# Two of seven residual subtractions go from VectorE to GpSimd at the two changes of the resident operand

## The chip, the cores and the metric

The kernel runs on one core of a Trainium2 chip. A core has five engines with a queue of instructions each: TensorE (PE, matrix products; PEld is its load of weights), VectorE (DVE), ScalarE (ACT), GpSimd (POOL) and SyncE (SP, which here only issues transfers). The engines wait for each other on semaphores. The time is device microseconds of one execution of the whole kernel; the figure to be predicted is the median of several.

## The reference: what is computed

One decoder block over 1024 tokens and 16 meta tokens, width 1024. After a norm, one wide projection gives eight matrices of width 1024. Two mixers work on them: a gated linear recurrence (`o`) and a pooling over trailing windows (`mixed`). What matters here is the end:

```python
y_hg = (o * jax.nn.silu(g_hg)) @ w_down_hg
y_pool = (mixed * pool_scale * jax.nn.silu(g_pool)) @ w_down_pool
merged = jax.nn.sigmoid(m_hg) * y_hg + jax.nn.sigmoid(m_pool) * y_pool
z = z + merged @ w_out
return rms_norm(z, final_norm_w)[:, N_META:]
```

All is float32, and the products are needed at nearly that precision.

## The kernel before

All large products are Strassen-Winograd products with seven instead of eight block products. A pair `p` is two blocks of 128 output columns; for each pair TensorE does the products `i` = 0 to 6. Two things are multiplied in each: a block of the weights (streamed, one block a product, held in a ring of four) and one of seven blocks of the activations, which stay in SBUF for many pairs (the resident operand: B11, B21, V6, V5, V7, B22 and V4 in the order of the products). Each factor is split in a high part (ScalarE rounds it to fp32r) and a low part (the float32 value less the high part, also fp32r), and a product is made of three parts of four matmuls of 128 x 512 each: high by high, and the two mixed ones. A new low part of the resident operand is needed in the last of the three parts of its product.

The resident operand is changed twice: ahead of pair 32 (`P_DH`, the first of the four pairs of `w_down_hg`) and ahead of pair 36 (`P_DP`, those of `w_down_pool`). The seven blocks are 128 x 2048 numbers each, high part 8 KB and low part 8 KB a partition. The new values are loaded into staging buffers (`stage`) earlier. As soon as a product of the last old pair has been done, ScalarE may write the high part of its block (`operand_high`, L1357), and after that VectorE the low part (`operand_low`, L2464): one subtraction of 2048 columns with both inputs in SBUF. V5, V6, V7 and V4 are sums of the blocks (L2474 to L2485), also made by VectorE.

Every engine's order is written out by hand. `change(f)` gives VectorE's order at change `f`: low parts of the weights (`ahead(p, i)` makes the one for three products later, L1894), the seven low parts, the adds of the quarters of an output pair (`add_11`, `add_22`, `add_12`; each has one input in PSUM), the four sums of a coming pair's weights, and `use`, which at the second change multiplies finished quarters by a gate (`gated_part`, L2493). `add_22` of a pair also frees the bank in PSUM that the pair's product 6 needs. GpSimd has little to do in this stretch: it issues the stores of gates up to pair 31 (L811), then of the sixteen gated parts of pairs 32 to 35 (L842), each after VectorE or ScalarE has made it, and then the load of the final norm's weights (L861). Its own arithmetic in the kernel is at the start (masks, constants) and single columns of inverse roots.

Of the kernel before, what the change touches and what calls it, by code (L numbers as in the profile page):

```python
# [5 lines left out]
ALU = mybir.AluOpType  # L6
ACT = mybir.ActivationFunctionType
AX = mybir.AxisListType
F32 = mybir.dt.float32
# [74 lines left out]
OUT_SUMS += [(p, s) for p in (OUT + 2, FINAL) for s in (S1, S2, S3, S4)]  # L84
V5_AT, V4_AT, V7_AT, V6_AT = range(4)
SLOT_COMB = {2: V5_AT, 3: V6_AT, 5: V7_AT, 6: V4_AT}
SLOT_BLOCK = {0: (0, 0), 1: (1, 0), 4: (1, 1)}


# [102 lines left out]
def hybrid_block(nc, x, meta, norm_w, wstream, pool_w, b_in, lb_logits, hg_norm_w, pool_scale, final_norm_w, out):  # L192
    names = ExitStack()
    with names:
        sem_names = [
            "params_loaded", "logits_loaded", "norm_row_loaded", "x_loaded0", "x_loaded1", "x_loaded2", "x_loaded3",
            "x_loaded4", "early_loaded", "third_begun0", "third_begun1", "third_made0", "third_made1", "fifth_made",
            "raw_loaded0", "raw_loaded1", "raw_loaded2", "lb_shifted", "lb_exp", "consts_made", "masks_made",
            "masks_spread", "near_spread", "pool_step", "vec_step", "act_step", "bias_made", "lb_made",
            "x_squared", "x_mean", "x_rstd", "h_row", "h_tr", "h_hi", "h_copied", "h_lo", "v5_made", "v5_hi",  # L200
            "v5_lo", "v6_made", "v6_hi", "v6_lo", "v7_made", "v7_hi", "v7_lo", "v4_made", "v4_hi", "v4_lo",
# [4 lines left out]
            "gates_done", "gs_made", "gate_done", "spill_made", "spill_stored0", "spill_stored1", "spill_stored2",  # L206
            "spill_stored3", "window_made", "p_hi", "pooled_done", "pgs_made", "pgate_done", "pw_loaded", "pw_hi", "pw_lo", "mix_mm", "c_made",
            "c_stored0", "c_stored1", "c_stored2", "c_stored3",
            "stage_loaded0", "stage_loaded1", "stage_made", "r_hi", "r_lo",
            "comb_loaded0", "comb_loaded1", "comb_loaded2", "comb_made", "comb_stored0", "comb_stored1", "comb_stored2", "out_loaded0", "out_loaded1", "out_loaded2", "out_loaded3", "out_loaded4", "out_loaded5",  # L210
            "out_loaded6",
            "g_loaded0", "g_loaded1", "part_made", "part_stored0", "part_stored1", "part_stored2", "part_stored3",
# [369 lines left out]
        def _(sp):  # L582
# [47 lines left out]
            def load_merge(u):  # L630

                n, t = QUARTERS[u % 4]
                if u == 0:
                    sp.wait_ge(S["r_lo"], 7 + R_V5 + 1)
                elif u == 1:
                    sp.wait_ge(S["part_made"], 16)
                sp.wait_ge(part_stored[u % 4], 16 * (u // 4 + 1))
                after(sp, S["m_made"], u - 2)
                blk = 2 * (u // 4) + n
                sp.dma_start(sp_in[u % 3][:, :], gate_dram[MP][blk, t]).then_inc(sp_loaded[u % 3], 16)  # L640
                sp.dma_start(pt_in[u % 3][:, :], part_dram[blk, t]).then_inc(sp_loaded[u % 3], 16)
# [58 lines left out]
        def _(pool):  # L700
# [132 lines left out]
            for p in range(P_MM, P_DH):  # L833
                for x in range(4):
                    store_spill(p, x)

            for u in range(16):
                x = u % 4
                n, t = QUARTERS[x]
                pool.wait_ge(S["part_made"], u + 1)  # L840
                after(pool, part_stored[x], 16 * (u // 4))
                pool.dma_start(part_dram[2 * (u // 4) + n, t], zq[x][:, :]).then_inc(part_stored[x], 16)  # L842

            def residual(p, n, t):

# [36 lines left out]
        def _(act):  # L882
# [110 lines left out]
            def last_quarter(p):  # L993

                kind, g = kind_of(p), (p - P_POOL) // 2
                act.wait_ge(S["mm_done"], POS[p, 6] + 1)
                src, dst, b = bank_of(p, 6)[:, :], quarter(p, 1, 0), bias_of(p, 1)
                if kind == "FV":
                    after(act, S["v_tr"], p // 2)
                    if p == 0:  # L1000
                        act.wait_ge(S["sums_made"], len(EARLY_SUMS))
                    ins = leave(dst, src, b, -1.0)
                elif kind in ("QG", "MG"):
                    r = p // 2 - 1
                    act.wait_ge(S["h_row"], CHUNKS + 1)
                    after(act, a_stored[0], 16 * r)
                    leave(dst, src, b, -1.0)
                    act.wait_ge(S["gate_done"], 2 * r + 1)
                    ins = act.activation(gs[:, :], src, ACT.Sigmoid, bias=b, scale=-1.0)
                elif kind == "U":  # L1010
                    if g:
                        act.wait_ge(S["window_made"], 2 * g)
                    else:
                        uu_free(act)
                    ins = leave(dst, src, b, -1.0)
                elif kind == "PG":
                    after(act, c_stored[2], 16 * g)
                    leave(dst, src, b, -1.0)
                    act.wait_ge(S["pgate_done"], 4 * g + 2)
                    ins = act.activation(pgs[1][:, :], src, ACT.Sigmoid, bias=b, scale=-1.0)  # L1020
                elif kind in ("QM", "MM", "MH"):
                    if p == 1:
                        act.wait_ge(S["h_tr"], CHUNKS + 1)
                    elif p == 16:
                        act.wait_ge(S["v_tr"], HEADS)
                    elif p == P_MM:
                        act.wait_ge(S["window_made"], 8)
                    elif p == P_MM + 1:
                        side_area_free(act)
                    else:  # L1030
                        act.wait_ge(spill_stored[3], 16 * STORES_OF[p - 1, 3])
                    ins = act.activation(dst, src, ACT.Sigmoid, bias=b, scale=-1.0)
                elif kind == "DH":
                    if p == P_DH:
                        act.wait_ge(spill_stored[3], 16 * STORES_OF[p - 1, 3])
                    else:
                        act.wait_ge(part_stored[3], 16 * (p - P_DH))
                    ins = leave(dst, src, b, -1.0)
                elif kind == "DP":
                    act.wait_ge(S["r_lo"], 10 if p == P_DP else 14)  # L1040
                    ins = leave(dst, src, b, -1.0)
                else:
                    if p == OUT:
                        act.wait_ge(S["m_made"], 16)
                    else:
                        act.wait_ge(S["sums_made"], sums_before(OUT + 2))
                        act.wait_ge(S["w_lo"], POS[OUT + 1, 0 if p == OUT + 1 else 6] + 1)
                    ins = leave(dst, src, b, -1.0)
                ins.then_inc(S["c21_done"], 1)
# [309 lines left out]
            for p in range(P_MH, LAST):  # L1359
                for i in range(PRODUCTS):  # L1360
                    during(p, i)
                    comb_and_stage(p, i)
                    if p in (P_DH - 1, P_DP - 1) and i in (1, 2, 4, 5):
                        operand_high((p + 1 - P_DH) // 4, i - 1 if i < 3 else i - 2)
                    elif p in (P_DH, P_DP) and i in (1, 2, 3):
                        operand_high((p - P_DH) // 4, i + 3)
                    elif p == P_DH + 1 and i == 4:
                        act.wait_ge(S["r_lo"], 7)
                        load_stage(1, 0)
                    elif p == P_DH + 1 and i == 6:  # L1370
                        load_stage(1, 1)
                    elif p == P_DH + 2 and i in (2, 3):
                        load_stage(1, i)
# [121 lines left out]
        def _(pe):  # L1495
# [31 lines left out]
            def operand_low_ready(p, i):  # L1527
                if p == 0 and i == 0:
                    pe.wait_ge(S["b11_lo"], 4)
                elif p == 0 and i == 1:  # L1530
                    pe.wait_ge(S["h_lo"], 4)
                elif p == 0 and i != 5:
                    pe.wait_ge(S[{2: "v6_lo", 3: "v5_lo", 4: "v7_lo", 6: "v4_lo"}[i]], 2)
                elif p in (P_DH, P_DP, OUT):
                    pe.wait_ge(S["r_lo"], 7 * ((p - P_DH) // 4) + slot_of(p, i) + 1)

            def meta_turn(p):

# [255 lines left out]
        def _(dve):  # L1794
# [136 lines left out]
            def quarter_free(p, x):  # L1931
# [33 lines left out]
                elif kind == "MH" or p == P_DH:  # L1965
                    dve.wait_ge(spill_stored[x], 16 * STORES_OF[p - 1, x])
                elif p == P_DP and x == 0:
                    dve.wait_ge(S["stage_made"], 8)
                    dve.wait_ge(S["r_lo"], 7 + R_V6 + 1)
                elif kind == "DP":  # L1970
                    dve.wait_ge(S["r_lo"], 7 + R_V6 + 1 if p == P_DP else 14)
                elif kind == "DH":
                    dve.wait_ge(part_stored[x], 16 * (p - P_DH))

# [492 lines left out]
            def stage_sum(f, v):  # L2467
# [9 lines left out]
                    dve.wait_ge(stage_loaded[1], 32 * f + 32)  # L2477
                    ins = dve.tensor_tensor(b12[:, :, :], b22[:, :, :], b12[:, :, :], ALU.subtract)
                elif v == R_V6:
                    dve.wait_ge(S["r_lo"], 7 * f + 1)  # L2480
                    ins = dve.scalar_tensor_tensor(b11[:, :, :], v5[:, :, :], -1.0, b22[:, :, :], ALU.mult, ALU.subtract)
                else:
                    dve.wait_ge(S["stage_made"], 4 * f + 3)
                    dve.wait_ge(S["r_lo"], 7 * f + 2)
                    ins = dve.scalar_tensor_tensor(b21[:, :, :], b11[:, :, :], -1.0, b21[:, :, :], ALU.mult, ALU.subtract)  # L2485
                ins.then_inc(S["stage_made"], 1)

# [23 lines left out]
            def change(f):  # L2511
# [25 lines left out]
                operand_low(f, R_V5)  # L2537
                ahead(q, 1)
                use(p, 3)
                operand_low(f, R_V7)  # L2540
                ahead(q, 2)
                operand_low(f, R_B22)
                ahead(q, 3)
                add_11(q)
                add_22(q)
# [280 lines left out]
```

## Time and profile before

| | us |
|---|---|
| median of three runs | 1038.07 (1037.08 to 1038.31) |
| the profiled execution | 1037.68 |
| its span, first to last instruction | 1035.5 |
| TensorE busy in it | 1013.8 |
| VectorE busy | 813.8 |
| ScalarE busy | 510.5 |
| GpSimd busy | 100.3 |

The span is what the profile covers; the execution's own time has 2.2 us more around it. All places below are microseconds from the start of the span. Rows of the timeline have the start, the time taken, engine, line, operation, output and inputs, and how many like it were merged; in brackets the idle time before it and what ended that.

### The profile page before, as it was taken

The numbers are of one execution on the slowest core, as the hardware profiler recorded it, in microseconds if no ns is written. First come the engines' busy times: TensorE is split into PE (matmuls) and PEld (weight loads), VectorE is DVE, ScalarE is ACT, GpSimd is POOL, SyncE is SP. The second block draws the span as 40 slices with busy tenths as digits, with TensorE's granted clock in tenths as the row PEclk, the third lists the DMA queues.
The fourth block names the chain that finished last, engine by engine and source line by source line (L and its number), as shares of the span: only waits on it lengthen the run. The fifth ranks groups of instructions, "written<-read, shape, count | busy, mean of one in ns | idle before, by whom it ended". The sixth has DMA issues, their size and how long they took to land.

```text
span 1035.5 us, 18554 instructions
## 1 busy us (share of the span) xinstructions
PE 1013.8 (98%) x7204; PEld 827.2 (80%) x7204; DVE 813.8 (79%) x1335; ACT 510.5 (49%) x860; POOL 100.3 (10%) x162
## 2 busy tenths in 40 slices
PE   7999999999999999999999999999999999999996
PEld 7767888888878787878888887788887888788885
DVE  7989786869787878787676768776678879988975
ACT  7764636363535453544353534344446436425664
POOL 6200000101010101010101010102110010000130
PEclk9999999999999999999999999999999999999999
DMA  7221111202020202022213121227882384658373
GB/s 279 52 82 63 42 62 30 75 22 83 21 83 22 83 21 74 31 83 72 87 45 103 44 92 59 92 82 259 293 298 97 127 328 144 213 192 322 82 165 122
DMA packets 46854, 117.17 MB, mean 113 GB/s; under 512 B 4880, under 2 KB 13072, under 8 KB 46768
## 3 DMA queue, kind: packets, MB, share of 16 engines
q1 hardware_dynamic: 23680, 70.33, 20.7%
q0 software_dynamic: 8976, 26.26, 8.0%
q10 hardware_dynamic: 14112, 19.41, 5.4%
q8 instruction: 57, 0.93, 0.4%
q14 instruction: 29, 0.24, 0.1%
HBM read 86.62 MB, written 29.36 MB: 112 GB/s over the span
## 4 chain that ended last, share of the span: by engine, by line
PE 81%; DVE 13%; issue 3%; ACT 2%; DMA 1%; POOL 0%; DVEq 0%; SPq 0%; ACTq 0%
PE acc L1618 67%; PE levels L1671 2%; DVE w_lo L1894 1%; PE miscs L1693 1%; PE miscs L1705 1%; PE miscs L1704 1%; DVE r_lo L2464 1%; PE acc L1560 1%; PE miscs L1500 1%; PE levels L1500 1%; DVE att L2051 1%; PE levels L1618 1%; DVE qx L2070 1%; PE miscs L1711 1%; PE miscs L1684 1%
## 5 line engine op out<-in xcount | busy, mean ns | idle before, releaser
L1618 PE MATMUL acc<-r_hi,w_hi 128*128 128x512 f32 x1200 | 331.8, 398 | 4.4 <-ACT second L991 1.7
L1618 PE MATMUL acc<-r_lo,w_hi 128*128 128x512 f32 x1200 | 328.5, 392 | 0.5 <-DVE r_lo L2464 0.4
L1618 PE MATMUL acc<-r_hi,w_lo 128*128 128x512 f32 x1200 | 322.0, 390 | 0.5 <-DVE w_lo L1894 0.5
L1618 PEld LDWEIGHTS acc<-r_lo,w_hi 128*128 128x128 f32 x1200 | 223.1, 188 | 53.6 <-issue 4.9
L1618 PEld LDWEIGHTS acc<-r_hi,w_lo 128*128 128x128 f32 x1200 | 225.1, 188 | 49.1 <-DVE w_lo L1894 1.0
L1618 PEld LDWEIGHTS acc<-r_hi,w_hi 128*128 128x128 f32 x1200 | 218.1, 188 | 52.8 <-ACT second L991 3.1
L901 ACT ACTIVATE w_hi<-sum 128x512 fp32r<-128x512 f32 x164 | 102.8, 627 | 165.5 <-DVE sum L1927 84.4
L1894 DVE TENSOR_TENSOR w_lo<-sum,w_hi 128x512 fp32r<-128x512 f32 x164 | 111.7, 685 | 54.4 <-ACT w_hi L901 54.0
L1894 DVE TENSOR_TENSOR w_lo<-raws,w_hi 128x512 fp32r<-128x512 f32 x120 | 82.0, 685 | 53.0 <-ACT w_hi L901 52.9
L901 ACT ACTIVATE w_hi<-raws 128x512 fp32r<-128x512 f32 x120 | 74.6, 624 | 26.2 <-PE acc L1618 25.0
L991 ACT ACTIVATE second<-acc,bias 128x512 f32<-128x512 f32 x31 | 21.2, 683 | 56.6 <-PE acc L1618 56.5
L795 POOL TENSOR_TENSOR o_rs<-o_ms,minus_half 128x8 f32<-128x8 f32 x8 | 16.0, 2003 | 306.8 <-DVE o_ms L2150 306.8
L991 ACT ACTIVATE first<-acc,bias 128x512 f32<-128x512 f32 x32 | 22.0, 689 | 37.1 <-PE acc L1618 37.1
L991 ACT ACTIVATE fifth<-acc,bias 128x512 f32<-128x512 f32 x31 | 21.3, 686 | 32.3 <-PE acc L1618 32.2
L2464 DVE TENSOR_TENSOR r_lo<-stage,r_hi 128x2048 fp32r<-128x2048 f32 x14 | 32.0, 2284 | 1.1 <-ACT r_hi L1357 1.1
L1929 DVE TENSOR_TENSOR sum<-sum,raws 128x512 f32<-128x512 f32 x38 | 26.3, 692 | 1.3
L1357 ACT ACTIVATE r_hi<-stage 128x2048 fp32r<-128x2048 f32 x14 | 26.8, 1913 | 0.0
L831 POOL DMA_DIRECT2D c_spill<-pg x16 | 8.6, 540 | 179.8 <-DVE pg L2397 179.3
L1925 DVE TENSOR_TENSOR sum<-raws 128x512 f32<-128x512 f32 x38 | 25.9, 683 | 0.0
L1927 DVE TENSOR_TENSOR sum<-sum,raws 128x512 f32<-128x512 f32 x38 | 25.9, 683 | 0.0
L1924 DVE TENSOR_TENSOR sum<-raws 128x512 f32<-128x512 f32 x38 | 25.9, 682 | 0.0
L1705 PE MATMUL miscs<-vv,att 128*128 128x128 f32 x128 | 24.8, 275 | 0.0
(312 smaller groups left out, 1305.8 us busy)
## 6 DMA issues: line engine op xcount, KB each, us to landing
raws<-in_wstream SPq DMA_DIRECT2D x80, 512.0 KB, 3.6
xin<-in_x SPq DMA_DIRECT2D x8, 512.0 KB, 6.5
a_spill<-gt POOLq DMA_DIRECT2D x16, 256.0 KB, 3.5
c_spill<-pg POOLq DMA_DIRECT2D x16, 256.0 KB, 2.7
comb<-in_wstream ACTq DMA_DIRECT2D x8, 512.0 KB, 6.2
comb_spill<-comb ACTq DMA_DIRECT2D x8, 512.0 KB, 4.5
smh_spill<-zq POOLq DMA_DIRECT2D x16, 256.0 KB, 4.3
stage<-a_spill ACTq DMA_DIRECT2D x4, 1024.0 KB, 10.1
```

The source lines that it names most:

```text
L901: act.activation(high_of(o), operand(o), ACT.Copy).then_inc(S["w_hi"], 1)
L991: return act.activation(dst, src, ACT.Identity, bias=b, scale=scale)
L1357: act.activation(r_hi[i][:, :, :], STAGED[i][:, :, :], ACT.Copy).then_inc(S["r_hi"], 1)
L1500: ins = pe.matmul(out_ap, a, b, start=first and n == 0, stop=final and n == 2, skip_group_check=partial)
L1618: ins = pe.matmul(bank[:, :], weights, moving, start=n == 0 and i in (0, 1, y_first), stop=n == 3 * KH - 1, skip_group_check=True)
L1705: ins = pe.matmul(dst, att[:, s], vv[:, s], start=False, stop=True)
L1894: dve.tensor_tensor(low_of(o), operand(o), high_of(o).bitcast(F32), ALU.subtract).then_inc(S["w_lo"], 1)
L1924: dve.tensor_tensor(sums[S1][:, :], a21, a22, ALU.add).then_inc(done, 1)
L1925: dve.tensor_tensor(sums[S3][:, :], a11, a21, ALU.add).then_inc(done, 1)
L1927: dve.tensor_tensor(sums[S2][:, :], sums[S1][:, :], a11, ALU.add).then_inc(done, 1)
L1929: dve.tensor_tensor(sums[S4][:, :], sums[S2][:, :], a12, ALU.add).then_inc(done, 1)
L2464: dve.tensor_tensor(r_lo[i][:, :, :], STAGED[i][:, :, :], r_hi[i][:, :, :].bitcast(F32), ALU.subtract) \
```

## The change

At both changes the low parts of V7 and B22 are subtracted by GpSimd, with the same operands and the same shape, and counted on a semaphore of their own, `r_lo_side`. The other five stay on VectorE, in the order B11, B21, V6, V5, V4, and `LOWERED` gives their place in the count `r_lo`. All who waited for one of the seven now wait on the count that it belongs to. In GpSimd's queue the pair of the first change stands behind the last store of gates, that of the second behind all sixteen stores of the gated parts.

```diff
+LOW_SIDE = (R_V7, R_B22)
+LOW_ORDER = [(f, i) for f in range(2) for i in (R_B11, R_B21, R_V6, R_V5, R_V4)]
+LOWERED = {key: n + 1 for n, key in enumerate(LOW_ORDER)}
...
@@ GpSimd's queue
             for p in range(P_MM, P_DH):
                 for x in range(4):
                     store_spill(p, x)
 
+            def operand_low(f, i):
+
+                pool.wait_ge(S["r_hi"], 7 * f + i + 1)
+                pool.tensor_tensor(r_lo[i][:, :, :], STAGED[i][:, :, :], r_hi[i][:, :, :].bitcast(F32), ALU.subtract) \
+                    .then_inc(S["r_lo_side"], 1)
+
+            operand_low(0, R_V7)
+            operand_low(0, R_B22)
+
             for u in range(16):
...
                 pool.dma_start(part_dram[2 * (u // 4) + n, t], zq[x][:, :]).then_inc(part_stored[x], 16)
+
+            operand_low(1, R_V7)
+            operand_low(1, R_B22)
...
@@ ScalarE: the last quarters of the DP pairs, the reload of staging
-                    act.wait_ge(S["r_lo"], 10 if p == P_DP else 14)
+                    if p == P_DP:
+                        act.wait_ge(S["r_lo"], LOWERED[1, R_V6])
+                    else:
+                        act.wait_ge(S["r_lo"], len(LOW_ORDER))
+                        act.wait_ge(S["r_lo_side"], 4)
...
-                        act.wait_ge(S["r_lo"], 7)
+                        act.wait_ge(S["r_lo"], LOWERED[0, R_V4])
+                        act.wait_ge(S["r_lo_side"], 2)
                         load_stage(1, 0)
...
@@ TensorE, before the part that reads a low part
-                elif p in (P_DH, P_DP, OUT):
-                    pe.wait_ge(S["r_lo"], 7 * ((p - P_DH) // 4) + slot_of(p, i) + 1)
+                elif p in (P_DH, P_DP):
+                    f = (p - P_DH) // 4
+                    if i in LOW_SIDE:
+                        pe.wait_ge(S["r_lo_side"], 2 * f + LOW_SIDE.index(i) + 1)
+                    else:
+                        pe.wait_ge(S["r_lo"], LOWERED[f, i])
+                elif p == OUT:
+                    pe.wait_ge(S["r_lo"], len(LOW_ORDER) + slot_of(p, i) + 1)
...
@@ VectorE, change(f)
                 operand_low(f, R_V5)
                 ahead(q, 1)
                 use(p, 3)
-                operand_low(f, R_V7)
                 ahead(q, 2)
-                operand_low(f, R_B22)
                 ahead(q, 3)
                 add_11(q)
                 add_22(q)
                 operand_low(f, R_V4)
```

## Rows read from the trace of the kernel before

**Rows 1.** The page: busy time of TensorE; shares of the chain that ended last.
```profile
PE 1013.8 (98%) x7204; PEld 827.2 (80%) x7204; DVE 813.8 (79%) x1335; ACT 510.5 (49%) x860; POOL 100.3 (10%) x162
...
PE 81%; DVE 13%; issue 3%; ACT 2%; DMA 1%; POOL 0%; DVEq 0%; SPq 0%; ACTq 0%
```

**Rows 2.** The chain in order of time, after the second change: start, us, what.
```profile
892.68 66.48 PE acc L1618 x292
...
978.20 32.82 PE acc L1618 x144
```

**Rows 3.** Waits of the weight loads, 775 to 905 us: total, times, longest.
```profile
PEld acc L1618 <- DVE r_lo L2464: 2.2, 5, 0.8
```

**Rows 4.** Timeline of TensorE, first change, products 4 to 6.
```profile
807.89 1.07 PE L1618 MATMUL acc<-r_lo,w_hi 128*128 128x512 f32 x4
...
809.71 1.07 PE L1618 MATMUL acc<-r_hi,w_lo 128*128 128x512 f32 x4
810.62 1.07 PE L1618 MATMUL acc<-r_lo,w_hi 128*128 128x512 f32 x4
...
812.45 1.07 PE L1618 MATMUL acc<-r_hi,w_lo 128*128 128x512 f32 x4
813.56 1.19 PE L1618 MATMUL acc<-r_lo,w_hi 128*128 128x512 f32 x4
```

**Rows 5.** Timeline of TensorE, second change: before V7's low part; V4's low part.
```profile
884.42 1.07 PE L1618 MATMUL acc<-r_hi,w_lo 128*128 128x512 f32 x4
...
892.68 1.20 PE L1618 MATMUL acc<-r_lo,w_hi 128*128 128x512 f32 x4
```

**Rows 6.** The subtraction's line, both changes: ns min/median/max, first and last start.
```profile
L2464 DVE TENSOR_TENSOR r_lo<-stage,r_hi x14: 2279/2283/2293, 781.3 to 890.3; 128x2048 fp32r<-128x2048 f32 x14
```

**Rows 7.** Timeline of GpSimd at the start of the kernel: two casts.
```profile
35.79 0.26 POOL L748 CAST mask<-mask 32x96 uint8<-32x96 f32 x1
36.10 0.20 POOL L747 CAST mask<-mask 32x32 uint8<-32x32 f32 x1
```

**Rows 8.** Groups by line of GpSimd, two fills: busy us, mean ns, idle before.
```profile
L758 POOL MEMSET mask<- 128x512 f32 x1 | 0.5, 514 | 0.0
...
L790 POOL MEMSET vm<- 128x128 f32 x1 | 0.2, 204 | 0.1
```

**Rows 9.** Timelines of GpSimd and VectorE: one column alone, and beside VectorE.
```profile
12.51 0.55 POOL L721 TENSOR_TENSOR x_rs<-x_ms,minus_half 128x1 f32<-128x1 f32 x1
...
24.06 1.27 DVE L1810 SCALAR_TENSOR_TENSOR hrow<-xin,x_rs,nw 128x1024 f32<-128x1024 f32 x1
...
24.22 1.52 POOL L721 TENSOR_TENSOR x_rs<-x_ms,minus_half 128x1 f32<-128x1 f32 x1 [3.18 <-DVE x_ms L1803]
```

**Rows 10.** Groups by line of VectorE, 33 to 38 us: beside casts, and without.
```profile
L1861 DVE TENSOR_TENSOR r_lo<-r_lo_f,r_hi 128x512 fp32r<-128x512 f32 x2 | 1.5, 744 | 0.5 <-ACT r_lo_f L936 0.5
...
L1894 DVE TENSOR_TENSOR w_lo<-raws,w_hi 128x512 fp32r<-128x512 f32 x1 | 0.7, 681 | 0.0
```

**Rows 11.** Timeline of VectorE: weights in the first change, sixteenth part in the second.
```profile
803.82 0.69 DVE L1894 TENSOR_TENSOR w_lo<-sum,w_hi 128x512 fp32r<-128x512 f32 x1
...
882.94 0.68 DVE L2493 TENSOR_TENSOR zq<-zq,gate_in 128x512 f32<-128x512 f32 x1
883.54 2.28 DVE L2464 TENSOR_TENSOR r_lo<-stage,r_hi 128x2048 fp32r<-128x2048 f32 x1
```

**Rows 12.** Timeline of GpSimd: its queue around both changes.
```profile
799.75 0.54 POOL L811 DMA_DIRECT2D smh_spill<-zq  x1 [0.23 <-issue]
...
883.92 0.54 POOL L842 DMA_DIRECT2D part_spill<-zq  x1 [2.87 <-DVE zq L2493]
888.87 0.54 POOL L861 DMA_DIRECT2D fnw<-in_final_norm_w  x1 [4.41 <-DMA part_spill<-zq]
```

**Rows 13.** Timeline of ScalarE: the high part of V7, both changes.
```profile
800.68 1.92 ACT L1357 ACTIVATE r_hi<-stage 128x2048 fp32r<-128x2048 f32 x1
...
877.38 1.92 ACT L1357 ACTIVATE r_hi<-stage 128x2048 fp32r<-128x2048 f32 x1
```

More of the change, by code:

```diff
@@ L197, in hybrid_block @@
             "x_loaded4", "early_loaded", "third_begun0", "third_begun1", "third_made0", "third_made1", "fifth_made",
-            "raw_loaded0", "raw_loaded1", "raw_loaded2", "lb_shifted", "lb_exp", "consts_made", "masks_made",
+            "raw_loaded0", "raw_loaded1", "raw_loaded2", "lb_shifted", "lb_exp", "consts_made",
             "masks_spread", "near_spread", "pool_step", "vec_step", "act_step", "bias_made", "lb_made",
@@ L208, in hybrid_block @@
             "c_stored0", "c_stored1", "c_stored2", "c_stored3",
-            "stage_loaded0", "stage_loaded1", "stage_made", "r_hi", "r_lo",
+            "stage_loaded0", "stage_loaded1", "stage_made", "r_hi", "r_lo", "r_lo_side",
             "comb_loaded0", "comb_loaded1", "comb_loaded2", "comb_made", "comb_stored0", "comb_stored1", "comb_stored2", "out_loaded0", "out_loaded1", "out_loaded2", "out_loaded3", "out_loaded4", "out_loaded5",
@@ L633, in load_merge @@
                 if u == 0:
-                    sp.wait_ge(S["r_lo"], 7 + R_V5 + 1)
+                    sp.wait_ge(S["r_lo"], LOWERED[1, R_V5])
                 elif u == 1:
@@ L1968, in quarter_free @@
                     dve.wait_ge(S["stage_made"], 8)
-                    dve.wait_ge(S["r_lo"], 7 + R_V6 + 1)
+                    dve.wait_ge(S["r_lo"], LOWERED[1, R_V6])
                 elif kind == "DP":
-                    dve.wait_ge(S["r_lo"], 7 + R_V6 + 1 if p == P_DP else 14)
+                    if p == P_DP:
+                        dve.wait_ge(S["r_lo"], LOWERED[1, R_V6])
+                    else:
+                        dve.wait_ge(S["r_lo"], len(LOW_ORDER))
+                        dve.wait_ge(S["r_lo_side"], 4)
                 elif kind == "DH":
@@ L2479, in stage_sum @@
                 elif v == R_V6:
-                    dve.wait_ge(S["r_lo"], 7 * f + 1)
+                    dve.wait_ge(S["r_lo"], LOWERED[f, R_B11])
                     ins = dve.scalar_tensor_tensor(b11[:, :, :], v5[:, :, :], -1.0, b22[:, :, :], ALU.mult, ALU.subtract)
@@ L2483, in stage_sum @@
                     dve.wait_ge(S["stage_made"], 4 * f + 3)
-                    dve.wait_ge(S["r_lo"], 7 * f + 2)
+                    dve.wait_ge(S["r_lo"], LOWERED[f, R_B21])
                     ins = dve.scalar_tensor_tensor(b21[:, :, :], b11[:, :, :], -1.0, b21[:, :, :], ALU.mult, ALU.subtract)
```

## The prediction

> **What bounds the kernel now.** I read the page first. TensorE is busy for 98% of the span and carries 81% of the chain that ended last; VectorE carries 13% of it [rows 1]. A change to VectorE or GpSimd can therefore move the time only where TensorE stands waiting, or is made to wait. Next I read the chain in order of time: from 892.68 us, the low part of the last operand of the second change, it is matrix products alone for over 100 us [rows 2]. What TensorE loses or gains before that point is found again at the end, in full. Then the waits of TensorE's weight loads over both changes: waits for a low part sum to 2.2 us in five places [rows 3]. That is the sum at which the edit aims.
>
> The timeline of TensorE shows what can be won. Four matmuls of a part take 0.91 us (809.71 to 810.62), so the part after 812.45 was due at 813.36 and came at 813.56: the first change loses 0.2 us at V4 [rows 4]. In the second the low part of V7 was due at 884.42 + 0.91 = 885.33. Six parts later (V7's low, three of B22, two of V4), at 885.33 + 6 x 0.907 = 890.77, V4's low part was due, and it came at 892.68 [rows 5]. That is 1.9 us. If no low part were ever late, the gain would be 0.2 + 1.9 = 2.1 us, 0.2% of the time. This is a ceiling.
>
> **The change part by part: what it removes.** Four subtractions leave VectorE, each 2.28 us [rows 6], 9.1 us in all. In the second change VectorE's queue paces TensorE (V7's low part, then the add for the bottom right quarter, then V4's low part), so up to the 1.9 us above could come from there. In the first it is nearly all hidden; uncovered there is 0.2 us.
>
> **What it adds: four subtractions on GpSimd.** The trace has no GpSimd operation with two inputs of this size, so I bound its duration T. Two casts of GpSimd that ran clear of VectorE took 0.20 us for 32 columns and 0.26 us for 96: 0.94 ns a column over 0.17 us fixed [rows 7]. A write alone: (514 - 204) / 384 = 0.81 ns a column [rows 8]. For 2048 columns the lowest end is one pass, 0.17 + 1.92 = 2.1 us; the highest is two reads and a write one after the other, 0.17 + 2048 x (2 x 0.94 + 0.81) = 5.7 us. I take two passes, one for each input, 0.17 + 2 x 1.92 = 4.0 us, because the cast shows that a read and a write overlap, and no row shows two reads that do.
>
> The Trainium skill, "GPSIMD Engine Reference", section Elementwise — side-by-side cycle accounting, gives 4497 ns on GpSimd for an addition of this size and 2293 ns on VectorE; the trace agrees with the second figure (2283 ns [rows 6]), and no run here shows the first. By it the sum below would be 8.7 us and the time 1046.4.
>
> **Do the two engines disturb each other?** The trace shows it, in small. A one-column GpSimd operation takes 0.55 us; the one that started at 24.22, when VectorE had just begun an operation with two SBUF inputs (24.06 to 25.33), took 1.52 us and ended 0.4 us after VectorE's [rows 9]. In the other direction VectorE's subtractions of 512 columns took 744 ns while GpSimd's casts ran, against 681 [rows 10]; those casts are short, so this bounds nothing for a long one. I take it that each waits for the other's whole instruction where both read two SBUF inputs. This holds for the low parts of weights too, which VectorE must make for every product.
>
> The Trainium skill, "SBUF — State Buffer", section Who interferes with whom, says that a VectorE instruction with two SBUF inputs and a GpSimd instruction that reads SBUF share one read interface and that the later one blocks until the first has finished. The trace agrees [rows 9] for GpSimd as the later one; for VectorE as the later one no row here shows it. By the rule the sum is the 6.6 us below, without it the 2.3 us of the first rival.
>
> **Second change, T = 4.0.** GpSimd's two subtractions stand behind all sixteen stores of the gated parts. The sixteenth part is made by VectorE at 882.94 [rows 11], and its store is issued at 883.92 and takes 0.54 us [rows 12]. V7's high part, in contrast, is ready at 877.38 + 1.92 = 879.3 [rows 13], so the place in the queue costs 5 us. VectorE follows the part with two low parts of weights (0.60 us from start to start, as 882.94 to 883.54 in these rows) and is out of the way at 884.8. V7's low part: 884.8 to 888.8, due 885.33. TensorE then needs 3 x 0.907 = 2.72 us to reach B22's low part: 891.5, but GpSimd delivers it at 888.8 + 4.0 = 892.8. Another 2.72 us to V4's low part: 895.5 (VectorE makes V4 from 892.8 to 895.1, in time). Against 892.68 this is **+2.8 us**; the 1.9 us of former waits are within it.
>
> **First change, T = 4.0.** The store ahead is out at 800.3 [rows 12], so GpSimd waits only for ScalarE: V7's high part ends at 800.68 + 1.92 = 802.6 [rows 13]. VectorE is in V5's low part then, and in a low part of weights to 804.5 [rows 11]. V7: 804.5 to 808.5, due 807.89 [rows 4], 0.6 late. VectorE's low weights for product 5 waited and run to 809.2, in time. B22: 809.2 to 813.2, due 810.62 + 0.6, 2.0 late. Behind it VectorE has the low weights of product 6 and two adds, the second of which frees the bank that product 6 needs (0.60 us each, done 815.1): 1.0 late. V4's low part follows to 817.3, 0.4 late. Sum 4.0, less the 0.2 that V4 waits now: **+3.8 us**. If GpSimd takes both subtractions without giving VectorE a turn, low weights are late in place of B22, and the end of the stage is the same.
>
> **What is moved or waits elsewhere.** Behind GpSimd's first pair stands the store of the first gated part, which VectorE has not begun by then; behind the second the load of the final norm's row at 888.87 [rows 12], which is first used after the next products: nothing. ScalarE's reload of the staging buffers and the adds of the later pairs now wait on both counters, whose last step is made several us ahead of them: nothing.
>
> **Sum.** 3.8 + 2.8 = 6.6 us on the profiled execution's own 1037.68 (span 1035.5 and 2.2 around it): 1044.3. The median shown, 1038.07, is 0.4 above that execution.
>
> **The rivals.** *No blocking:* the engines run side by side. For it speaks that VectorE lost only 63 ns to the casts. Then the first change has V7 at 806.6 and B22 at 810.6, both in time, and wins 0.2; the second starts at 884.5 and gives 892.5 + 2.72 - 892.68 = +2.5. Total +2.3: 1040.0.
>
> *Three passes,* T = 5.7 with blocking: the first change 2.3 + 3.7 + 1.4 - 0.2 = 7.2, the second 884.8 + 11.4 + 2.72 - 892.68 = 6.2; 1051.1. For it: the output is rounded to fp32r, which no GpSimd row shows.
>
> *Not slower:* GpSimd subtracts at the rate of one pass, T = 2.1. Then even with blocking B22 is there at 809.4 in the first change (-0.1), and in the second V7 comes at 886.9 and TensorE reaches V4's low part at 892.3 (-0.4): 1037.2. It decides below about T = 2.8. Against it: two operands and only a shared way in.
>
> *Faster by more than 0.2%:* the ceiling of 2.1 us is 0.2%, so only a T far below one pass with an earlier start would do.
>
> **How the numbers follow.** About 0.2% (2.1 us) is what a measurement of this kernel can tell from none. Blocking with T from 3.5 to 5: 0.60. No blocking: 0.15. T of 5.7 or more: 0.12. One pass: 0.09. Faster: 0.04. So faster 0.04, same 0.10, slower 0.86, with a little of the no-blocking case under 0.2%. The range reaches from the no-blocking time, 1039.8, to most of the way to three passes, 1050.
>
> **What would show it.** GpSimd's subtractions on the trace at 4 us or more; the first of the second change starting after 884.4; TensorE waiting for GpSimd at V7 and B22, about 3.5 and 1.3 us in the second change; in the first, waits for B22 and for the add before product 6; VectorE's low weights starting where a GpSimd subtraction ends. The prediction is wrong if T is near 2, or if VectorE's operations run on under GpSimd's, which takes the 3.8 us away.

## The result: 0.8% slower, and the profile after

The median went from 1038.07 to 1046.85 us (1045.01 to 1047.43 in four runs), a ratio of 1.0083 with a 95% interval of 1.0071 to 1.0095: 8.8 us slower. The forecast was 1044.3, with a range of 1039.8 to 1050. The profiled execution took 1047.4 us, span 1045.7.

The page of the changed kernel, its parts 1, 2 and 4. The second row is the granted clock of TensorE in 40 equal slices of the span, in tenths of full speed (9 stands for 90% or more).

```profile
PE 1016.7 (97%) x7204; PEld 829.6 (79%) x7204; DVE 815.8 (78%) x1331; ACT 510.6 (49%) x860; POOL 120.2 (11%) x166
...
PEclk9999999999999999999999999999999999899998
...
PE 81%; DVE 12%; issue 3%; ACT 2%; POOL 1%; DMA 1%; DVEq 0%; SPq 0%; ACTq 0%
```

VectorE gave away four operations of 2.28 us and is nevertheless busy for 2 us longer than in [rows 1]. GpSimd is now in the chain. The granted clock falls below 9 in a slice within the run (the last slice is the kernel's end), and it is the slice of the second change.

GpSimd's four subtractions, from its timeline (the first row has both of the first change merged):

```profile
803.30 10.67 POOL L843 TENSOR_TENSOR r_lo<-stage,r_hi 128x2048 fp32r<-128x2048 f32 x2 [2.37 <-ACT r_hi L1376]
...
889.97 4.73 POOL L843 TENSOR_TENSOR r_lo<-stage,r_hi 128x2048 fp32r<-128x2048 f32 x1
...
894.66 4.56 POOL L843 TENSOR_TENSOR r_lo<-stage,r_hi 128x2048 fp32r<-128x2048 f32 x1
```

The last one follows GpSimd's own, and VectorE has nothing with two SBUF inputs under way when it starts: 4.56 us is the cost of one, twice VectorE's 2.28. The first pair took 5.3 us each on the average, with waiting in it: the first of them, 5.68 us long, started while VectorE's V5 was running, to 804.5. Now VectorE at the same times:

```profile
804.44 5.09 DVE L1920 TENSOR_TENSOR w_lo<-sum,w_hi 128x512 fp32r<-128x512 f32 x1
...
809.45 5.07 DVE L1920 TENSOR_TENSOR w_lo<-sum,w_hi 128x512 fp32r<-128x512 f32 x1
...
890.24 0.68 DVE L2009 TENSOR_TENSOR mm<-acc,first 128x512 f32<-128x512 f32 x1
896.92 0.69 DVE L2018 SCALAR_TENSOR_TENSOR mm<-acc,fifth 128x512 f32<-128x512 f32 x1 [6.00 <-PE acc L1644]
897.53 3.83 DVE L2494 TENSOR_TENSOR r_lo<-stage,r_hi 128x2048 fp32r<-128x2048 f32 x1
```

This is the blocking. A low part of weights takes 0.69 us [rows 11]; two of them took 5.09 and 5.07, each while a subtraction of GpSimd ran, and ended about 0.6 us after it (809.53, against 803.30 + 5.68 = 808.98). V4's low part took 3.83 instead of 2.28; it ended 2.1 us after GpSimd's last (894.66 + 4.56 = 899.22, against 901.36). The adds at 890.24 and 896.92 stood beside GpSimd's subtractions as well, and took 0.68 and 0.69: they have one of their two inputs in PSUM. TensorE:

```profile
806.70 1.07 PE L1644 MATMUL acc<-r_hi,w_hi 128*128 128x512 f32 x4
809.58 1.20 PE L1644 MATMUL acc<-r_hi,w_lo 128*128 128x512 f32 x4 [1.82 <-DVE w_lo L1920]
...
811.54 1.08 PE L1644 MATMUL acc<-r_hi,w_hi 128*128 128x512 f32 x4
814.57 1.84 PE L1644 MATMUL acc<-r_hi,w_lo 128*128 128x512 f32 x4 [1.95 <-DVE w_lo L1920]
816.21 1.91 PE L1644 MATMUL acc<-r_lo,w_hi 128*128 128x512 f32 x4
817.92 1.26 PE L1644 MATMUL acc<-r_hi,w_hi 128*128 128x512 f32 x4
819.02 1.08 PE L1644 MATMUL acc<-r_hi,w_lo 128*128 128x512 f32 x4
819.94 1.07 PE L1644 MATMUL acc<-r_lo,w_hi 128*128 128x512 f32 x4
...
889.92 1.07 PE L1644 MATMUL acc<-r_hi,w_lo 128*128 128x512 f32 x4
894.76 2.07 PE L1644 MATMUL acc<-r_lo,w_hi 128*128 128x512 f32 x4 [3.77 <-POOL r_lo L843]
896.63 1.91 PE L1644 MATMUL acc<-r_hi,w_hi 128*128 128x512 f32 x4
898.33 1.91 PE L1644 MATMUL acc<-r_hi,w_lo 128*128 128x512 f32 x4
900.04 1.17 PE L1644 MATMUL acc<-r_lo,w_hi 128*128 128x512 f32 x4
...
902.89 1.07 PE L1644 MATMUL acc<-r_lo,w_hi 128*128 128x512 f32 x4
```

Two things are to be seen. The waits stand where VectorE or GpSimd is late: for the low weights of products 4 and 5 in the first change, for V7's low part in the second. And after the second and third of these waits, a part of four matmuls no longer takes 0.907 us but up to 1.7 (816.21 to 817.92, 898.33 to 900.04). The windows of those stretches (length, busy time of PE, PEld, DVE, ACT, POOL, granted clock, DMA share, GB/s):

```profile
814.50:819.00 4.50, 4.43 (x12) 3.49 (x13) 4.50 (x6) 0.00 (x0) 0.00 (x0) 0.62 0.00 0
...
894.70:901.00 6.30, 6.24 (x16) 4.96 (x17) 4.08 (x2) 0.63 (x1) 5.03 (x3) 0.56 0.11 36
901.00:906.00 5.00, 5.00 (x23) 4.11 (x23) 4.97 (x9) 0.99 (x2) 0.00 (x0) 1.00 0.22 79
```

TensorE's clock had gone from its upper level, 2.4 GHz, to the lower, 1.2 GHz, for most of the first two stretches, and was up again in the third. Before, it is 1.00 in all of them; the first two:

```profile
814.50:819.00 4.50, 4.50 (x22) 3.71 (x21) 4.46 (x8) 1.85 (x4) 0.00 (x0) 1.00 0.00 0
894.70:901.00 6.30, 6.30 (x30) 5.21 (x29) 6.20 (x11) 3.28 (x6) 0.00 (x0) 1.00 0.15 34
```

**Where the time went**, from the starts of the same parts in both profiles. The spans differ by 10.2 us (1045.7 less 1035.5). 0.6 us had gathered before the changes. In the first change V4's low part comes at 819.94 against 813.56 [rows 4]: 5.8 us more besides that 0.6, made of waits of 2.0 (809.58, due 807.61) and 2.1 (814.57, due 812.45) and of 1.7 us by the lower clock. Then 0.9 is given back. Of this 0.7 is a wait of TensorE for VectorE ahead of the second change (in the kernel before, the two parts from 868.19 to 870.70 take 2.51 us for 1.81), which is gone, since TensorE now comes later. In the second change V4's low part is at 902.89 against 892.68 [rows 5], 4.7 us more: a wait of 3.9 for V7 (894.76, due 890.83), 2.7 by the lower clock, less the 1.9 that the kernel before waited there. Between 0.1 and 0.2 us of each of the two clock terms is not the clock: in the filled run below, the two parts after a wait (893.07 to 895.01) take 1.94 us for 1.81 at a granted clock of 1.00.

### The profile page after: what moved, and what is told of

Its sections match the earlier page's. It is cut to its first block, busy times and chain, and to the rows that moved or that the text cites. A ratio compares the mean times of both kernels' runs of the same rounds, so it can differ in the third digit from the quotient of the medians.

```text
span 1045.7 us, 18564 instructions
## 1 busy us (share of the span) xinstructions
PE 1016.7 (97%) x7204; PEld 829.6 (79%) x7204; DVE 815.8 (78%) x1331; ACT 510.6 (49%) x860; POOL 120.2 (11%) x166
## 4 chain that ended last, share of the span: by engine, by line
PE 81%; DVE 12%; issue 3%; ACT 2%; POOL 1%; DMA 1%; DVEq 0%; ACTq 0%; SPq 0%
PE acc L1644 67%; DVE w_lo L1920 2%; PE levels L1697 2%; PE miscs L1719 1%; PE miscs L1731 1%; PE miscs L1730 1%; PE acc L1586 1%; PE miscs L1520 1%; PE levels L1520 1%; DVE att L2081 1%; PE levels L1644 1%; DVE qx L2100 1%; PE miscs L1737 1%; PE miscs L1710 1%; DVE kt L2097 1%
## 5 line engine op out<-in xcount | busy, mean ns | idle before, releaser
L1920 DVE TENSOR_TENSOR w_lo<-sum,w_hi 128x512 fp32r<-128x512 f32 x164 | 120.7, 740 | 54.2 <-ACT w_hi L916 53.9
L2494 DVE TENSOR_TENSOR r_lo<-stage,r_hi 128x2048 fp32r<-128x2048 f32 x10 | 24.4, 2440 | 1.6 <-ACT r_hi L1376 1.6
```

The costliest lines, as they stand in the source:

```text
L1920: dve.tensor_tensor(low_of(o), operand(o), high_of(o).bitcast(F32), ALU.subtract).then_inc(S["w_lo"], 1)
L2494: dve.tensor_tensor(r_lo[i][:, :, :], STAGED[i][:, :, :], r_hi[i][:, :, :].bitcast(F32), ALU.subtract) \
```

## Experiments

The theory after the result: GpSimd takes 4.6 us; it and VectorE hold off each other's instructions where both read two inputs from SBUF; TensorE's clock falls after long waits. The rivals: it is only GpSimd's slowness, or its place in the queue; and for the clock, that it falls for a reason other than the waits. All are compared with the kernel before, run beside them: 1037.37 us (nine runs) with the single changes, the filled waits and the pieces, 1037.39 (21 runs) with the others. Differences are taken from these, and the changed kernel's is 8.8.

**One change at a time.** For the first, VectorE's order of the second change is as before, and for the other the reverse:

```diff
-LOW_SIDE = (R_V7, R_B22)
+LOW_SIDE = {0: (4, 5), 1: ()}
...
+                if R_V7 not in LOW_SIDE[f]:
+                    operand_low(f, R_V7)
                 ahead(q, 2)
+                if R_B22 not in LOW_SIDE[f]:
+                    operand_low(f, R_B22)
```

`R_V7` is 4 and `R_B22` is 5; the other run has `{0: (), 1: (4, 5)}`.

> GpSimd makes V7's and B22's low parts at the first change alone; at the second all seven are VectorE's, as before. Theory (GpSimd takes about 4.6 us, it and VectorE block each other for whole instructions, and TensorE's clock falls after the long waits): the first change cost 5.8 us in the changed kernel's profile, so about 1043 (1038.1 before, 1046.9 after), with two low parts of weights of about 5 us on VectorE. Rival (GpSimd is only slow, no blocking): V7 in time, B22 about 1 us late, so about 1039, all low parts of weights at 0.7 us.

> GpSimd makes V7's and B22's low parts at the second change alone. Theory: 4 to 5 us over before, about 1042.5; this comes from the place in GpSimd's queue and the 4.6 us, since VectorE has nothing with two SBUF inputs to do in V7's time. The rival without blocking expects almost the same here, +3.7. If the two changes add up, this and the run with the first alone together cost 8.8 us.

Measured: 1041.96 (ratio 1.0041, 1.0029 to 1.0054), 4.6 us more, and 1041.30 (1.0038, 1.0024 to 1.0051), 3.9 us more. Together 8.5, against 8.8 for the whole: the two changes cost separately and add up. The first alone is far from the 1.0 us that slowness without blocking allows; its two low parts of weights take 10.07 us together, and in its profile the 5.7 us that V4 comes later shrink by 0.9 up to the second change, as in the changed kernel. In the second alone, V7 is 3.9 us late (889.97, due 886.03), and the six parts from there to V4's low part take 1.9 us longer than at 0.907 each, by the lower clock (0.72 from 889 to 895) and a short wait for B22 (0.45 us of its weight load).

**One subtraction in place of two.** `LOW_SIDE = {0: (4,), 1: ()}`.

> Against the kernel before, V7's low part at the first change alone goes to GpSimd. By blocking, one low part of weights takes 5.1 us and TensorE waits for it about 2.0 us; B22 and V4 on VectorE follow it directly and come in time or a few tenths late: about 2 us, 1039.5, and no fall of the granted clock, or a short one, after this one wait. By slowness alone V7 would be in time and the kernel as fast as before, 1037.4 to 1038.

Measured: 1039.43 (1.0018, 1.0010 to 1.0027), 2.0 us more. VectorE's two low parts of weights, merged, and then TensorE:

```profile
803.82 5.69 DVE L1922 TENSOR_TENSOR w_lo<-sum,w_hi 128x512 fp32r<-128x512 f32 x2
...
809.43 2.28 DVE L2496 TENSOR_TENSOR r_lo<-stage,r_hi 128x2048 fp32r<-128x2048 f32 x1
```

```profile
806.13 1.07 PE L1646 MATMUL acc<-r_hi,w_hi 128*128 128x512 f32 x4
808.96 1.20 PE L1646 MATMUL acc<-r_hi,w_lo 128*128 128x512 f32 x4 [1.76 <-DVE w_lo L1922]
810.00 1.08 PE L1646 MATMUL acc<-r_lo,w_hi 128*128 128x512 f32 x4
810.92 1.08 PE L1646 MATMUL acc<-r_hi,w_hi 128*128 128x512 f32 x4
```

One of the two low parts is blocked, the other takes its usual time. TensorE waits 1.9 us for it (808.96 less the due 807.04) and for V7 itself not at all, and the clock stays up. So 2 us is the price of one blocked low part of weights, and slowness alone costs nothing here: V7, which takes GpSimd 5.67 us with its wait for VectorE, is in time.

**TensorE kept busy in its waits.** Matmuls whose result nothing reads go into a bank of PSUM that is unused at this time:

```diff
+            FILL = {(32, 4, 0): 8, (32, 5, 0): 8, (36, 4, 1): 16}
...
+                for n in range(FILL.get((p, i, low), 0)):
+                    k = n % KH
+                    pe.matmul(lev[:, :], w_hi[slot][:, k * P:(k + 1) * P], r_hi[i][:, k, :], start=True, stop=True,
+                              skip_group_check=True)
...
+                            fill(p, i, 0)
                             weights_low_ready(p, i)
...
+                            fill(p, i, 1)
                             operand_low_ready(p, i)
```

> The changed kernel, with TensorE kept busy in its three longest waits by matmuls into an unused bank whose result nothing reads: 8 ahead of the low weights of products 4 and 5 at the first change, 16 ahead of V7's low part at the second, 1.8 and 3.6 us. Theory (the clock falls because TensorE stands still): granted clock 1.00 in all stages; the stretches at half rate cost 1.7 and 2.7 us, of which about 2 us would have been waiting anyway, so about 1044.5, and B22's low part is now waited for. Rival (the clock falls for another reason): it falls here too, and the time is 1046.9 or more.

Measured: 1044.98 (1.0076, 1.0063 to 1.0088; 1044.85 to 1045.91 in five runs), 7.6 us more than before. TensorE at the second change, and the two windows:

```profile
889.06 3.79 PE L1598 MATMUL levels<-r_hi,w_hi 128*128 128x512 f32 x16
893.07 1.20 PE L1657 MATMUL acc<-r_lo,w_hi 128*128 128x512 f32 x4 [0.22 <-POOL r_lo L845]
894.10 1.07 PE L1657 MATMUL acc<-r_hi,w_hi 128*128 128x512 f32 x4
895.01 1.07 PE L1657 MATMUL acc<-r_hi,w_lo 128*128 128x512 f32 x4
897.60 1.20 PE L1657 MATMUL acc<-r_lo,w_hi 128*128 128x512 f32 x4 [1.52 <-POOL r_lo L845]
```

```profile
814.50:819.00 4.50, 4.45 (x20) 3.30 (x19) 4.50 (x6) 0.00 (x0) 0.00 (x0) 1.00 0.00 0
...
894.70:901.00 6.30, 4.78 (x22) 3.60 (x21) 6.30 (x5) 0.29 (x1) 3.37 (x2) 1.00 0.26 83
```

The clock stays at its upper level in all stages, with more work done: that it falls because TensorE stands still is shown by this. The five runs have a mean granted clock of 0.997 to 0.998, the changed kernel's four 0.992 to 0.996. What it costs is less sharp. By the times it is 1.2 us (7.6 against 8.8, with intervals that overlap), or 1.9 from median to median. By the profiles it is 2.0: from the offset at the start of each change to V4's low part, the first change costs 4.4 us here and 5.8 in the changed kernel, the second 4.1 and 4.7. That is half of the 4.4 us that the stretches at the lower level took, because B22's low part, which the slow TensorE never waited for, is now waited for (897.60, due 895.92), as the prediction had it.

**Earlier in GpSimd's queue.** At the second change the pair stands ahead of the stores of parts 15 and 16.

```diff
             for u in range(16):
+                if u == 14:
+                    for i in LOW_SIDE[1]:
+                        operand_low(1, i)
```

> The changed kernel, but at the second change GpSimd's two subtractions stand ahead of the stores of the last two gated parts, so that they can start when V7's high part is ready, about 4.5 us earlier. If the place in GpSimd's queue is what the second change costs, V7 comes almost in time, B22 too, and the time falls by 3 to 4 us, to about 1043. If the shared way in is what costs, VectorE loses there what TensorE no longer waits for at V7: V5's low part or the low weights of products 3 to 5 start 4 to 5 us late, and the time is 1046 to 1049.

Measured: 1050.19 (1.0124, 1.0110 to 1.0138), 12.8 us slower than before, 4.0 more than the changed kernel. VectorE's rows:

```profile
884.53 5.09 DVE L2525 TENSOR_TENSOR zq<-zq,gate_in 128x512 f32<-128x512 f32 x1
889.54 6.58 DVE L2496 TENSOR_TENSOR r_lo<-stage,r_hi 128x2048 fp32r<-128x2048 f32 x1
```

A gated part (0.68 us in [rows 11]) and V5's low part (2.28) now stand still for GpSimd, and TensorE waits 8.5 us for V5's. The gated part writes plain float32, so it is not the rounded output of a low part that is held up. The time lies above the 1046 to 1049 that was expected of blocking. The late place in the queue was not the cost. It was the better place: in the changed kernel VectorE has nothing with two SBUF inputs to do from 890.33 to V4's low part at 897.53.

**Only B22, second change.** `LOW_SIDE = {0: (), 1: (R_B22,)}`, ahead of the stores of parts 15 and 16.

> Against the kernel before, B22's low part at the second change alone goes to GpSimd, ahead of the last two stores. If a subtraction taken from VectorE, which paces TensorE here, is a gain, 0.5 to 1.5 us faster than before (about 1036.5). If VectorE loses 4.6 us of the shared way in for 2.28 us of its own, about 2 to 4 us slower, 1040 to 1041.5, with one operation of VectorE of about 5 us.

Measured: 1042.22 (1.0045, 1.0032 to 1.0057), 4.8 us slower, a little more than expected. One low part of weights takes 5.06 us, TensorE waits 2.9 and 1.5 us, and its clock falls once more (0.57 from 887 to 895).

**GpSimd's subtractions in four pieces.**

```diff
-                pool.tensor_tensor(r_lo[i][:, :, :], STAGED[i][:, :, :], r_hi[i][:, :, :].bitcast(F32), ALU.subtract) \
-                    .then_inc(S["r_lo_side"], 1)
...
+                for k in range(KH):
+                    ins = pool.tensor_tensor(r_lo[i][:, k, :], STAGED[i][:, k, :], r_hi[i][:, k, :].bitcast(F32), ALU.subtract)
+                ins.then_inc(S["r_lo_side"], 1)
```

> Both changes, each of GpSimd's subtractions cut into four of 512 columns. Theory (one engine holds the shared way in for a whole instruction): VectorE's low parts of weights wait for at most one piece, so about 1.9 us in place of 5.1, GpSimd's four pieces take about 5 to 7 us with VectorE's turns between them; the first change costs about 4 instead of 5.8, so about 1045. Rival (VectorE is kept out as long as GpSimd has work): low parts of weights of about 5 us and the time of the changed kernel, 1046.9 or a little more.

Measured: 1054.41 (1.0158, 1.0144 to 1.0172), 17.0 us more than before: far slower, where the theory expected an improvement. Its rows of VectorE and then of TensorE in the first change:

```profile
803.70 1.78 DVE L1923 TENSOR_TENSOR w_lo<-sum,w_hi 128x512 fp32r<-128x512 f32 x1
```

```profile
810.06 1.20 PE L1647 MATMUL acc<-r_lo,w_hi 128*128 128x512 f32 x4 [2.07 <-POOL r_lo L846]
...
817.51 2.08 PE L1647 MATMUL acc<-r_lo,w_hi 128*128 128x512 f32 x4 [4.44 <-POOL r_lo L846]
```

The half of the theory on blocking held: VectorE's low weights wait for one piece (1.78 us, not 5.1), so the way in is held for an instruction. What failed is my time for GpSimd. Eight pieces took 14.9 us in the first change and 12.1 in the second, in place of 10.7 and 9.25 for two whole ones, since now VectorE comes between them, with operations of up to 2.28 us. TensorE waits for GpSimd instead, and the clock falls further (0.51 from 904 to 911). The second change separates the pieces' own cost from VectorE's turns. From the second piece on they start 1.22 to 1.24 us apart (894.03 to 901.39), so eight alone would take 9.8 us, 0.6 more than two whole ones; the other 2.3 of the 12.1 are turns of VectorE, nearly all in the last piece, which stood for V4's low part and took 3.31 us.

**A shorter way on VectorE.** The ceiling of the prediction says that 1.9 us could be had at the second change by relieving VectorE. So, in the kernel before, without GpSimd, three operations were moved behind V4's low part:

```diff
-                use(p, 2)
+                if f == 0:
+                    use(p, 2)
...
-                use(p, 3)
+                if f == 0:
+                    use(p, 3)
...
-                add_11(q)
+                if f == 0:
+                    add_11(q)
                 add_22(q)
                 operand_low(f, R_V4)
                 ahead(q, 4)
                 ahead(q, 5)
+                if f == 1:
+                    add_11(q)
+                    use(p, 2)
+                    use(p, 3)
```

> No work on GpSimd: the kernel before, but at the second change VectorE makes the last two gated parts and the top left add of the new pair after V4's low part instead of ahead of it (1.8 us of VectorE's time moved off the way to V4). If VectorE's queue is what TensorE waits for there, up to 1.8 us are gained, about 1035.8 to 1036.5; if the later steps (weight sums of the next pair, the loads behind the last part) then come late, nothing or a loss.

Measured: 1037.32 (1.0000, 0.9991 to 1.0009), no change. TensorE's rows, V4's low part and the next pairs:

```profile
890.29 1.19 PE L1618 MATMUL acc<-r_lo,w_hi 128*128 128x512 f32 x4
...
897.86 1.20 PE L1618 MATMUL acc<-r_hi,w_hi 128*128 128x512 f32 x4 [0.92 <-ACT first L990]
...
909.67 1.19 PE L1618 MATMUL acc<-r_hi,w_hi 128*128 128x512 f32 x4 [0.62 <-DVE mm L1988]
```

The stage is 0.6 us earlier from the start here; without that V4's low part is 1.8 us earlier than 892.68, as hoped. Then two new waits take it back, the second of them at the end of a chain through the store of a gated part that GpSimd issues at 892.94 (the last two go out there, behind VectorE's later gated parts) and a load of weights that SyncE issues behind it. No version here beats the kernel before.

## Why the prediction was right, and what it left out

*Direction and cause* were right: the blocking and GpSimd's time cost more than VectorE's relief could bring, at most 2.1 us by the ceiling and nothing in the one run that went for it. The rival without blocking is refuted by the two low parts of weights of 5 us and by the first change alone (+4.6, where it had -0.2, or 1.0 with the measured duration).

*The duration T* was mis-sized: 4.0 us by two passes at the cast's rate, 4.56 measured unhindered. The Trainium skill's 4497 ns ("GPSIMD Engine Reference", Elementwise — side-by-side cycle accounting) is within 2% of it.

*The blocking* went as assumed: VectorE's instruction starts, stands for GpSimd's whole instruction, and then takes its usual time. That VectorE waits as the later one, which no row of before showed, is what the Trainium skill, "SBUF — State Buffer", Who interferes with whom, says too; the adds with one input in PSUM were not held up.

*The first change*, +3.8, was +4.6 alone. GpSimd took its turn ahead of the low weights of product 4, not after them, so these and those of product 5 were late (2.0 and 2.1), and the forecast waits for V7, B22 and the add did not come. The prediction had late low weights only for a GpSimd that gives VectorE no turn; it gave one, between its two subtractions. The end of the stage is near the forecast only without the lower clock: 4.4 us later in the filled run, with a T above the 4.0 of the sum. *The second change*, +2.8, was +3.9 alone: V7 was 3.9 late as TensorE saw it, for 3.5 forecast, by the longer T. The 1.3 for B22 came only as a short wait, and in the changed kernel not at all, because TensorE ran slowly ahead of it: in place of that 1.3 stand the 1.9 us of longer parts. Together that is nearly the whole of the 1.1 us more. The 5 us that the prediction charges to the place in the queue were no cost: an earlier place made the kernel 4.0 us slower.

*TensorE's clock* is the step that is missing. The sum took every part after a wait at 0.907 us. After the waits, 4.4 us of the profile, about 0.3 of it for the slower start after any wait, went to the lower clock, and keeping TensorE busy brings back 1.2 to 2.0 of it. With T = 4.5 and the same recipe the prediction had 8.7 us, and the measured 8.8 seems to fit it, but it fits by compensation: the clock is in the 8.8, and 0.9 are given back between the changes, which the prediction did not foresee either. It took what TensorE loses or gains before 892.68 to be found again in full. Losses are from there on, but not from the first change to the second, where a former wait was swallowed; and the one gain that was made there, 1.8 us by the shorter way on VectorE, was lost again behind it, where the moved operations now stood. One small slip stands in the range: the rival without blocking sums to 1040.0, and the range gives it as 1039.8.

## What to carry to other kernels

Moving an elementwise operation with two SBUF inputs from VectorE to GpSimd relieves VectorE only if VectorE has nothing with two SBUF inputs to do meanwhile: here 2.28 us saved cost 4.6 us of standing still, with a short operation that TensorE needed caught behind it. Where VectorE had nothing of the kind to do, at the second change, the move still cost 3.9 us, because TensorE waited for the slower engine's 4.6 us and VectorE could not use the time. Price the blocked neighbour and the moved operation's own longer way, not only the time saved. And a wait of TensorE can cost more than its length, because the clock may come down; whether it did is read from the granted clock of the stretch behind the wait.

## What the runs showed of the hardware

In the first change a second subtraction of GpSimd and VectorE took turns: VectorE's low weights, held up by V7's subtraction, ran when that ended, and the next were held up by B22's; neither engine was kept out for longer than one instruction of the other. After the wait of 1.82 us at 809.58 the clock stayed at its upper level; it was down after the one of 1.95 that ended 5 us later (814.57), and after the single one of 3.77. The changed kernel's four runs go with their clock: 1045.01 us at a mean granted clock of 0.996, 1046.29 at 0.993, and 1047.40 and 1047.43 at 0.992.
